# Expert rounds of 32 slots in four column strips, a ring of two whole experts, x kept in DRAM, and a three-operation scan

## The edit

Rounds have 32 slots, so up to 64 rounds can be. Each of PE's products in a round works in four column strips of 32 rows by 256 columns, and DVE, ACT and the turning work on 256 columns. `h2` is stored in an order that fits two turned blocks in place of four. The scatter uses four row strips.

The ring has twelve slots: two whole experts, in turns even and odd. A slot's next load waits for the last round of the expert two back, unit by unit. Down units lie as two pieces of 8 KB per partition. All twelve are loaded ahead of the rounds; for the last one x (1 MB) is stored to DRAM and read back, with gate 2 and the final gain spread over partitions, behind the last expert's loads into slot 0.

The scan is on DVE alone: both directions and both token groups in one layout, per step one operation on 384 columns, two on 192. Chunk 5 is computed behind chunk 4, ahead of `y_part`. SP stores and reads the windows, ahead of `wglu`. The bias rows are loaded behind `loc` and split behind the scan; the copies of `zc` wait for that. The PE stage that spread gate 2 and the final gain (L855) is gone, and the end works on 1024 columns at a time.

```diff
-SL_ = 64
+SL_ = 32
...
 HALF = 512
...
+NSLOT = 12
+UNITS_E = 6
+SCRATCH = 2048
...
+        SL = at("SL", W_OFF, [P, 2, NC + 1, 2, G])
+        scan_p = at("scan_p", W_OFF + 25344, [P, 2, 2 * G])
...
         ufT = at("ufT", W_OFF + 26624, [P, 2, 2, L])
...
+        a4c = at("a4c", GA + 2048, [P, 2, 2, 2 * G])
...
+        g2s = at("g2s", RING + 8192, [P, D])
+        gfs = at("gfs", RING + 12288, [P, D])
+        yo = at("yo", RING + SLOT, [P, 2, D])
+
...
+        g2_dram = nc.dram_tensor("gate2_rows", [2, D], F32, kind="Internal").ap()
 
...
             ins.then_inc(bank_drained[(first[stage] + i) % NB], 1)
 
 
-        OUT = [[ps[:, 2 * tau + dh, :] for dh in range(2)] for tau in range(2)]
-        pG, pU, pX, pT = (ps[:, b, :] for b in (4, 5, 6, 7))
+        OUT = [[ps[:, dq, tau * QU:(tau + 1) * QU] for dq in range(4)] for tau in range(2)]
+        pG, pU, pX, pY = (ps[:, b, 0:QU] for b in (4, 5, 6, 7))
...
+        def slot(turn, i):
+
+            r = ring[UNITS_E * turn + i][:, :, :]
+            if i < 4:
+                return r.rearrange("p k c -> p (k c)")
+            return r.rearrange("p (q k) c -> p q (k c)", q=2)
+
+        def half_of(w, i):
+
+            if i < 4:
+                return w.rearrange("(b p k) c -> b p (k c)", b=2, p=P)[i % 2]
+            return w.rearrange("(b q p k) c -> b p q (k c)", b=2, q=2, p=P)[i % 2]
...
+                    sp.wait_ge(sem("windows"), 2)
+                    load(kd_dram.rearrange("(b r) c -> r b c", r=P), KK[:, :, :], "kd_out")
                     sp.wait_ge(sem("kd_out"), 16)
+                    win = kd_dram.rearrange("(k g h) c -> g h k c", g=2, h=HS)
+                    for g2 in range(2):
+                        for jj in range(CH):
+                            r0 = 64 * g2 + 16 * jj
+                            load(T[r0:r0 + 16, :, :], win[g2, :, :, (3 - jj) * HS:(7 - jj) * HS], "T_in")
                     sp.wait_ge(sem("scratch_dead"), 1)
                     load(wglu[:, :, :], w_glu[0].rearrange("(k p) c -> p k c", p=P), "wglu_in")
+                    sp.wait_ge(bank_full, first["loc"] + 12)
+                    for n_ in range(3):
+                        for i, t in ((0, b_gate), (1, b_up)):
+                            load(braw[NE * n_:NE * (n_ + 1), i, :], t[0], "braw_in")
...
+            def prefetch(e, i):
+                sp.dma_start(slot(e, i), half_of(W6[i][0][0, e], i)).then_inc(unit_in[e][i], 16)
+
+            for i in range(3):
+                last = max(n for n in early_id.values() if n % 3 == i)
+                sp.wait_ge(early_used[i], last // 3 + 1)
+                prefetch(0, i)
...
             sp.wait_ge(sem("s5_read"), 1)
+            load(wout[:, :, :], w_out[0].rearrange("(k p) c -> p k c", p=P), "wout_in")
             sp.wait_ge(sem("du_dead"), 6)
-            load(wout[:, :, :], w_out[0].rearrange("(k p) c -> p k c", p=P), "wout_in")
...
+            sp.wait_ge(sem("mod_rows"), 6)
+            for s in range(2):
+                load(g2_dram[s].rearrange("(q i) -> q i", q=4), mod[s:P:32, 5 * MODW:6 * MODW], "kept")
+
+            sp.wait_ge(bank_full, first["o"] + 4)
+            for i in range(2):
+                prefetch(1, i)
+            sp.wait_ge(bank_full, first["sh2"] + 4)
+            load(brt[:, :], b_router, "route_in")
+            load(bdn[:, :], b_down[0], "route_in")
             sp.wait_ge(sem("x2_ready"), 4)
             sp.wait_ge(sem("ss_ready"), 4)
-            load(brt[:, :], b_router, "route_in")
-            load(bdn[:, :], b_down[0], "route_in")
...
-            for s in range(2):
-                load(gains[s:P:32, 0, :], norm_f_g.rearrange("(q i) -> q i", q=4), "gainf_in")
-            first_expert(1)
...
-            def refill(e, phase, i, done, done_before):
...
-                if i >= 2:
-                    sp.wait_ge(unit_used[i - 2], done)
-                else:
-                    sp.wait_ge(unit_used[i + 4], done_before)
-                w = W6[i][0][0].rearrange("e (b p k) c -> e b p (k c)", b=2, p=P)
-                sp.dma_start(flat(ring[2 * pair_slot(phase, i // 2) + i % 2]),
-                             w[bass.ds(e, 1), W6[i][1]].rearrange("e p x -> (e p) x")).then_inc(unit_in[i], 16)
...
+            load(x_dram, x_tok[:, :, :].rearrange("p t d -> p (t d)"), "kept")
+            for i in range(2, 5):
+                prefetch(1, i)
+            sp.wait_ge(sem("kept"), 16 * 3)
+            sp.wait_ge(bank_full, first["lg"] + 1)
+            prefetch(1, 5)
...
+            with sp.Fori(1, NE // 2) as pair:
+                for turn in range(2):
+                    e = 2 * pair + turn
+                    done = rounds_before(e - 1)
+                    for i in range(UNITS_E):
+                        w = W6[i][0][0]
+                        if i < 4:
+                            src = w.rearrange("e (b p k) c -> e b p (k c)", b=2, p=P)[bass.ds(e, 1), i % 2]\
+                                .rearrange("e p x -> (e p) x")
+                        else:
+                            src = w.rearrange("e (b q p k) c -> e b p q (k c)", b=2, q=2, p=P)[bass.ds(e, 1), i % 2]\
+                                .rearrange("e p q x -> (e p) q x")
+                        sp.wait_ge(unit_used[i], done)
+                        sp.dma_start(slot(turn, i), src).then_inc(unit_in[turn][i], 16)
+
+            done = rounds_before(NE - 1)
+            sp.wait_ge(unit_used[0], done)
+            load(x_end[:, :, :].rearrange("p t d -> p (t d)"), x_dram, "end_in")
+            for b in range(4):
+                load(g2s[32 * b:32 * b + 32, :], g2_dram[b % 2:b % 2 + 1, :].broadcast_to([32, D]), "end_in")
+            load(gfs[:, :], norm_f_g.rearrange("(a d) -> a d", a=1).broadcast_to([P, D]), "end_in")
...
-        def scan(eng, chain, parts):
...
-            pool.wait_ge(sem("windows"), 2)
...
-            scan(pool, sem("scan_pool_chain"), [(1, SPLIT, NP)])
...
-            pool.wait_ge(sem("y_filled"), 1)
-            pool.wait_ge(sem("glu_filled"), 1)
+            pool.wait_ge(sem("scan_dve"), 1)
             link(pool.tensor_copy(bias3[:, :, :], braw[:, :, :]))
             link(pool.tensor_tensor(r1[:, :, :], braw[:, :, :], bias3[:, :, :], ALU.subtract))
...
-            for j in range(2, 5):
+            for j in range(2, 6):
                 mod_chunk(j)
...
-            mod_chunk(5)
-            turn_tokens("h2T", h2, "h2_ready")
+            turn_tokens("h2T", h2, "h2_ready", lambda kt: slice(QU * (kt // 2) + kt % 2, QU * (kt // 2) + QU, 2))
...
-                    for dh in range(2):
-                        rows = slice(64 * dh, 64 * dh + 64)
-                        ins = pe.matmul(OUT[tau][dh], selT[rows, tau * P:(tau + 1) * P], ys[rows, :],
+                    for dq in range(4):
+                        rows = slice(32 * dq, 32 * dq + 32)
+                        ins = pe.matmul(OUT[tau][dq], selT[rows, tau * P:(tau + 1) * P], ys[rows, :],
...
-                            pe.wait_ge(unit_in[i], 16 * e + 16)
-                        for fh in range(2):
-                            ins = pe.matmul(out[64 * fh:64 * fh + 64, :], XT[:, k % 4, (k // 4) * 64:(k // 4) * 64 + 64],
-                                            w(i)[:, k % 4, fh * HALF:(fh + 1) * HALF], start=False,
+                            pe.wait_ge(unit_in[turn][i], 16 * pair + 16)
+                        for fq in range(4):
+                            ins = pe.matmul(out[32 * fq:32 * fq + 32, :], XT[:, k % 2, (k // 2) * 32:(k // 2) * 32 + 32],
+                                            w(i)[:, k % 4, fq * QU:(fq + 1) * QU], start=False,
                                             stop=(k == KD - 1), skip_group_check=True)
                         if k % 4 == 3:
                             ins.then_inc(unit_used[i], 1)
                     if m == 0:
-
-                        pe.wait_ge(sem("ys_ready"), R + 1)
                         gather(R + 1)
...
-                for n in range(4):
-                    ins = tr(pG[:, n * P:(n + 1) * P], acts[:, n::4])
+                for n in range(2):
+                    ins = tr(pA[:, n * P:(n + 1) * P], acts[:, n::2])
...
+                    act.wait_ge(sem("bias_rest"), 1)
+                    act.copy(bias3[64:96, :, :], r1[64:96, :, :]).then_inc(sem("bias_third"), 1)
...
+            def for_experts(row, q):
+
+                h = row.rearrange("p (b kk r k) -> p b r kk k", b=2, kk=2, k=2)[:, q // 2, 64 * (q % 2):64 * (q % 2) + 64]
+                return h, lambda a: a.rearrange("p (r kk k) -> p r kk k", kk=2, k=2)
...
-            scan(dve, sem("scan_dve_chain"), [(0, 0, NP), (1, 0, SPLIT)])
+            def both(step):
+                return SL[:, :, step, :, :].rearrange("p r d x -> p r (d x)")
+
+            for step in range(NC):
+                link(dve.tensor_tensor(scan_w[:, :, :, :], a4c[:, :, :, :],
+                                       both(step).unsqueeze(1).broadcast_to([P, 2, 2, 2 * G]), ALU.mult))
```

(59 more changed lines are left out.)

349 lines of the change are left out of this document (130 added, 219 removed), and 2 rows, old and new, of the table STAGES.

## The computation

```
shift1, scale1, gate1, shift2, scale2, gate2 = split(silu(cond) @ w_ada + b_ada)      # w_ada 1024 x 6144
h  = rms_norm(x) * (1 + scale1) + shift1 ;  u = h @ w_in
y  = [ S5(u[:, :768]) , Fourier(u[:, 768:]) ]      # S5: 48 groups, both directions, diagonal complex states of 64
x  = x + gate1 * (y @ w_out)
h2 = rms_norm(x) * (1 + scale2) + shift2
top-4 of 32 experts by h2 @ w_router + b_router, softmax over the four: comb
x  = x + gate2 * ( sum over e of comb_e * [ (up + 1) * gate * sigmoid(1.702 gate) ] @ w_down_e + comb @ b_down )
     gate = min(h2 @ w_gate_e + b_gate, 7),  up = clip(h2 @ w_up_e + b_up, -7, 7)
out = rms_norm(x) * norm_f_g
```

## The kernel as it stood

| | us |
|---|---|
| median of 3 runs (lowest, highest) | 1296.27 (1291.06, 1296.44) |
| profiled execution, its own time | 1296.12 |
| its span, first to last instruction | 1294.2 |
| PE busy | 1136.2 (88%) |
| DVE busy | 391.6 (30%) |
| ACT busy | 178.0 (14%) |
| POOL busy | 80.3 (6%) |
| granted TensorE clock, mean | 0.949 |
| DMA | 446.46 MB, mean 345 GB/s |

### Profiler output for the unedited kernel

The page is one execution under the profiler, slowest core; times in us unless marked ns, Lnnn a source line. Parts: engine busy times, 40 slices in busy tenths (PEclk is TensorE's granted clock), DMA queues, the critical chain, the costliest instruction groups (busy, mean ns, idle before and its releaser), DMA issues.

```text
span 1294.2 us, 17167 instructions
## 1 busy us (share of the span) xinstructions
PE 1136.2 (88%) x6470; PEld 481.8 (37%) x6471; DVE 391.6 (30%) x964; ACT 178.0 (14%) x273; POOL 80.3 (6%) x158
## 2 busy tenths in 40 slices
PE   1629747886899999999999999999999999999994
PEld 1416627734233333333333333333333333333331
DVE  6982693225121112211122111221112211221113
ACT  1201300212011111111111111111111111111111
POOL 4000681004000000000000000000000000000000
PEclk9859887996799999999999999999999999999998
DMA  7900691716399999999999999799999899999992
GB/s 153 411 21 1 158 411 65 323 27 268 158 426 428 427 427 429 429 429 389 428 429 429 428 428 428 318 427 427 429 427 429 374 371 430 428 428 428 427 428 72
DMA packets 44099, 446.46 MB, mean 345 GB/s; under 512 B 8734, under 2 KB 9110, under 8 KB 19398
## 3 DMA queue, kind: packets, MB, share of 16 engines
q1 hardware_dynamic: 43270, 444.35, 82.9%
q0 software_dynamic: 480, 1.13, 0.4%
q10 hardware_dynamic: 320, 0.57, 0.1%
HBM read 444.60 MB, written 1.44 MB: 345 GB/s over the span
## 4 chain that ended last, share of the span: by engine, by line
PE 76%; DVE 19%; issue 3%; ACT 1%; DVEq 0%; SPq 0%; DMA 0%; POOL 0%; ACTq 0%
PE ps L936 37%; PE ps L964 19%; PE ps L893 5%; PE ps L587 3%; PE ps L835 2%; PE ps L780 2%; DVE upc L1524 2%; DVE actT L1534 2%; DVE acts L1532 2%; PE ps L704 2%; PE ps L820 1%; PE ps L929 1%; DVE gm L1158 1%; DVE ca L1158 1%; DVE scan_p L492 1%
## 5 line engine op out<-in xcount | busy, mean ns | idle before, releaser
L936 PE MATMUL ps<-ring,XT 128*64 128x512 f32 x2240 | 494.3, 594 | 0.0
L936 PEld LDWEIGHTS ps<-ring,XT 128*64 128x64 f32 x2240 | 160.8, 137 | 308.7 <-issue 302.4
L964 PE MATMUL ps<-ring,actT 128*64 128x512 f32 x1120 | 248.0, 595 | 2.9
L964 PEld LDWEIGHTS ps<-ring,actT 128*64 128x64 f32 x1120 | 77.3, 137 | 151.1 <-issue 139.9
L1522 DVE TENSOR_SCALAR gcl<-ps 128x512 f32<-128x512 f32 x35 | 24.2, 691 | 331.5 <-PE ps L936 331.5
L1524 DVE TENSOR_SCALAR upc<-ps 128x512 f32<-128x512 f32 x35 | 24.2, 691 | 283.9 <-PE ps L936 283.9
L893 PE MATMUL ps<-h,sel 128*64 128x512 f32 x288 | 69.4, 604 | 4.0 <-DVE sel L1490 4.0
L912 PE MATMUL ps<-ys,selT 64*128 64x512 f32 x288 | 71.5, 615 | 0.7 <-ACT ys L1133 0.7
L1131 ACT COPY selT<-ps 128x256 f32<-128x256 f32 x35 | 13.1, 374 | 356.3 <-PE ps L587 356.3
L1133 ACT COPY ys<-ps 128x512 f32<-128x512 f32 x35 | 20.5, 586 | 238.2 <-PE ps L964 238.2
L1128 ACT ACTIVATE sgm<-gcl 128x512 f32<-128x512 f32 x35 | 22.0, 630 | 215.5 <-DVE gcl L1522 215.5
(11 more groups left out here) (272 smaller groups left out, 857.2 us busy)
## 6 DMA issues: line engine op xcount, KB each, us to landing
ring<-in_w_gate SPq DMA_DIRECT2D x64, 2048.0 KB, 16.9
ring<-in_w_up SPq DMA_DIRECT2D x64, 2048.0 KB, 17.8
ring<-in_w_down SPq DMA_DIRECT2D x64, 2048.0 KB, 19.3
ring<-in_w_ada SPq DMA_DIRECT2D x12, 2048.0 KB, 12.1
ring<-in_w_in SPq DMA_DIRECT2D x2, 2048.0 KB, 13.6
wout<-in_w_out SPq DMA_DIRECT2D x1, 4096.0 KB, 13.8
wglu<-in_s_w_glu SPq DMA_DIRECT2D x1, 2304.0 KB, 16.6
cst<-in_constants SPq DMA_DIRECT2D x1, 784.0 KB, 4.8
```

The costliest lines, as they stand in the source:

```text
L936: ins = pe.matmul(out[64 * fh:64 * fh + 64, :], XT[:, k % 4, (k // 4) * 64:(k // 4) * 64 + 64], w(i)[:, k % 4, fh * HALF:(fh + 1) * HALF], ...
L964: ins = pe.matmul(pX[64 * dh:64 * dh + 64, :], actT[:, k % 4, (k // 4) * 64:(k // 4) * 64 + 64], w(i)[:, k % 4, dh * HALF:(dh + 1) * HALF] ...
```

## Timing with the edit

Change in run time: -3.3%.

The changed kernel takes 1251.93 us (median, 1250.6 to 1255.46) beside 1296.36 for the kernel before: a ratio of 0.9666 (95% interval 0.9629 to 0.9703), about 44 us less. Run once more beside other kernels it took 1248.96 us, ratio 0.9622 (0.9595 to 0.9648). The forecast was 1237, its range 1218 to 1265. Direction, mechanism and the stated range held; the point was 15 us too low, and the first result lies 2 us above the main forecast's own range of 1222 to 1250, the second inside it.

What follows compares the result with a forecast made beforehand. PE was taken to bound the kernel, with loads bounding it after: first refill 329.2, 2 us until bytes flow, 882 of loads, 5 of end loads, 15.7 of end give span 1235, time 1237 us, range 1218 to 1265.

Steps and rivals of the forecast that it cites:

- main forecast: The whole kernel at 1237 us, own range 1222 to 1250, chance 0.72.
- What bounds, before and after: Expert part: PE bound before, DMA some 30 us behind; afterwards loads bound, 882 us against 724 us of PE.
- One round: Expert part: a round falls from 26.75 to 14.2 us; 51 rounds need 724 us.
- lower bound of 12.5 us: One expert round if the 3.73 us between up and down, and the biases, halve as well.
- Scan, y, `rank`, bias split: Front: scan step 1.37 us, y from 198.7 behind chunk 5, `rank` at 0.2, bias split hidden with 7 us spare.
- The rounds begin at 326: Front before the expert part: savings together 10.5 us, so the first round moves from 336.40 to 326.
- 329.2 forecast: First refill of the ring, 3.2 us after the first round begins; it left at 342.26 before.
- Loads at 428 GB/s: Expert loads: 30 experts x 29.4 us = 882 us; 8 KB down pieces cost 0 to 14 us, taken as 0.
- End loads 5 us, landed by 1219: Behind the last unit: x, gate and final gain, 2.1 MB, 5 us; DVE starts at 1219, then 15.7 us.
- the first: Rival on expert loads: below 428 GB/s or with holes; 1251 us (down alone) to 1280 us (all); chance 0.15.
- The second, a PE that does not get ahead: Rival on expert rounds: PE runs cold between load waits; near 1700 us if all rounds do; chance 0.06.
- The third: Rival on the front: it gains nothing, rounds begin at 336 to 342; 1247 to 1253 us; chance 0.07.

Runs made afterwards that it cites:

- half the bytes: Every refilled unit loads only half its bytes, the other half stale: changed kernel 1101.69 us, kernel before 1291.59 us.
- the identity matmuls: Changed kernel plus ten unread identity products ahead of the turning of h2 and ten ahead of the first gather: 1241.23 us, ratio 0.9573.
- the pieces: Changed kernel with the two down units read in 16 KB pieces instead of 8 KB: 1243.36 us, ratio 0.9604.
- a short ring: Changed kernel with refills waiting as in the kernel before, so only eight of twelve slots are ahead: 1304.97 us.
- 3.66 us more per round: Changed kernel with the down product computed twice in every round: 1301.24 us.

## Review

### Why the prediction was right, and where its size was off

- *What bounds, before and after.* Right: half the bytes leave the old rounds at 941 us and take 150 us off the changed kernel.
- *One round.* Forecast 14.2 us, measured 14.18, term by term: 3.50 for 8 steps (3.4), 0.86 for the gather (0.86), the DVE operations 0.43 each (0.424). By the estimate from the Trainium skill, "TensorE: Matmul & The Clock Gate", section Measured speedup vs the span model, a step would have taken 0.56 us; the trace does not agree for 32-column strips, 3.66 us for eight steps with their tail being 0.43 a step. The forecast's 51 x 14.2 left out 31 loop ends of 0.5 to 1.0 us; they are hidden here, and count where a round has no slack. The lower bound of 12.5 us does not follow from its terms, which add up to 13.4; nothing rested on it.
- *Scan, y, `rank`, bias split.* Right: 0.56, 0.36 and 0.36 us, y directly behind chunk 5, `rank` 0.20; POOL's split ended at 220.6, DVE's copies of zc began at 229.7. That y came at 198.41 (198.7) is luck: with this front it began between 194.7 and 200.9, and in the kernel before at 198.41 and 201.44 in two executions.
- *The rounds begin at 326.* The term that was mis-sized: 333.01. Up to the turning of h2 the front was 3.4 us ahead (294.81 against 298.23; forecast 3.9), of which 2.2 lie ahead of the projection (254.09 against 256.29) and are no more than executions differ by: the kernel before with half its bytes began it at 251.50. From the projection to the turning it gained 1.2, as forecast; from the turning to the first round it took 38.2 us as before (298.23 to 336.40), where 6.6 us less had been forecast. The forecast priced chunk 5's move by its own 5.30 us and not by what it did for its neighbours: ahead of h2 it had kept PE working, and the turning ran at the full clock, 1.94 us; now PE waits 4.36 us there and it takes 3.69. The logits behind it slowed too, so they ended as before. Likewise halving the first gather was booked as a gain of time; the old 3.43 us gather ended with the clock going up and `bdn` took 4.16 us, the new one takes 1.94 and `bdn` 7.19. The first gate product, at half clock, adds 0.9 to the refill. Together 7.9 us at the first refill (329.2 forecast); the identity matmuls gave 7.0 of them back, 6.3 ahead of the first round (294.91 to 326.78 is 31.9 us).
- *Loads at 428 GB/s.* 426: from the first refill to the last down product 889.6 us against 883.8. The value 0 for the 8 KB pieces was wrong; they cost 4.3 us of the 0 to 14 that I had bounded.
- *End loads 5 us, landed by 1219.* DVE started 7.6 us behind the start of the last down product against 6, at 297 and 107 GB/s. The end itself took 15.8 (15.7).

The sum: 7.9 + 5.8 + 1.6 = 15.3 us, the whole distance. Of it the runs show 7.0 for the clock, 4.3 for the pieces, and about 2.5 to be had at the end; some 2 us of the refill and of the load stretch stay open.

Of the rivals, the first happened in its small form (426, without holes). The second, a PE that does not get ahead, was shown by force: with a short ring, or 3.66 us more per round, the gain is gone. The third did not happen as written; but counted from the projection the rounds began only 1.2 us earlier, because of the cold clock that it did not name. The second rival's cold rounds are in the trace and hidden as forecast, here an up half at 3.60 us after a wait, and the next half at full speed again:

```profile
709.90 3.60 PE L876 MATMUL ps<-ring,XT 128*32 128x256 f32 x32 [1.99 <-DMA ring<-in_w_up]
714.80 1.93 PE L876 MATMUL ps<-ring,XT 128*32 128x256 f32 x32 [1.29 <-DMA ring<-in_w_up]
```

A half at the lower level, 3.6 us, stays under its load of 4.9.

### What to carry to other kernels

When a change takes the bound from one engine to the loads, the time is no longer a sum over rounds: it is when the first load can leave, the bytes over the rate, and what follows the last byte, and each us at either end counts in full. Price a moved or halved piece of TensorE work also by what ran fast behind it. And look at the ring as part of the speed: without a ring that evens out long and short stretches, faster rounds gained nothing here. Work moved ahead of a stretch that varies by 6 us between executions shows in a time only when it is counted from a mark behind that stretch.

### What the runs showed that I had not expected

- PE worked almost without a gap from 322.8 us on, and the granted clock stayed at 0.50 until 338. What it did there were the first gather, `bdn` and the first gate product; with 4.26 us of identity matmuls ahead of them the clock was up by 321. Why those products did not raise it is not shown.
- Pieces of 8 KB in a third of the units cost 2 GB/s (426 against 428). At the end 0.5 MB of gate rows landed over 3.7 us, the final gain, as much, over 1.9.
- A later load need not stand behind the weights already in the queue: three of four gate loads landed before the last unit, issued ahead of them, and it came 1.8 us late.
- Reading weight rows as pairs of columns four apart made 64 passes 3.69 us instead of 3.50.
